# A delta rule prepared a step early, with one transfer for both directions' blocks, and second attention's sums in pairs

## The edit

In the delta rule the two directions' `mt` and `xq` become halves of common tiles, and one transfer moves a diagonal block of both. The difference of decays is made by ScalarE as a rectified sum for each head instead of by VectorE as a minimum, followed by a drain and the exponential; it, the spreading of the decays and the product kk are made one step earlier. v and k are transposed for step t at the end of turn t, k_state and rest come a turn earlier than they did, and the order of each engine is changed to fit; of the block inversion, the part of size 4 comes after the first state update instead of before it. In the second attention the sums of squares are made for two tiles at a time, into two groups of 32 partitions, and the inverse roots are split into two fp32r parts (64 partitions each) that one fp32r matmul adds and spreads, where it was an fp32 matmul. The core of the diff:

```diff
     def sp_delta(sp):
 
         sp.wait_ge(d_y, 1)
         for u in range(2):
-            sp.dma_start(scr_in[u], uu[0:LANES, :]).then_inc(d_cut[u], 16)
-        for u in range(2):
-            sp.wait_ge(d_cut[u], 16)
-        back = [scr_out[u].rearrange("w (r l) (a b) -> l a (w r) b", l=NBLK, b=BASE) for u in range(2)]
+            sp.dma_start(scr_in[u], uu[0:LANES, :]).then_inc(d_cut, 16)
+        sp.wait_ge(d_cut, 32)
+        cells = scr_in.rearrange("u (r l) (a b) -> l a (u r) b", l=NBLK, b=BASE)
+        back = scr_out.rearrange("u w (r l) (a b) -> l a (u w r) b", l=NBLK, b=BASE)
         for n in range(STEPS):
             for u in range(2):
-                cut_blocks(sp, n, u)
+                sp.wait_ge(d_mt[u], n + 1)
+            for bl in range(NBLK):
+                src, k = diagonal(lowers[n % 2], bl)
+                sp.dma_start(cells[bl, 0:k, :, 0:k], src).then_inc(d_cut, 16)
+            sp.wait_ge(d_cut, 32 + 16 * NBLK * (n + 1))
+            sp.wait_ge(d_y, n + 1)
             for u in range(2):
-                sp.wait_ge(d_cut[u], 16 + 16 * NBLK * (n + 1))
-                sp.wait_ge(d_y, n + 1)
                 blocks_of = (uu[0:LANES, :], raw[32:32 + LANES, :])[u]
                 sp.dma_start(blocks_of, scr_in[u]).then_inc(d_in, 16)
             sp.wait_ge(d_y, n + 2)
             sp.wait_ge(d_yout, 32 * (n + 1))
             for u in range(2):
                 sp.wait_ge(d_cleared[u], n + 1)
-                for bl in range(NBLK):
-                    dst, k = diagonal(delta[u]["xq"][n % 2], bl)
-                    sp.dma_start(dst, back[u][bl, 0:k, :, 0:k]).then_inc(d_x0[u], 16)
+            for bl in range(NBLK):
+                dst, k = diagonal(inverses[n % 2], bl)
+                sp.dma_start(dst, back[bl, 0:k, :, 0:k]).then_inc(d_x0, 16)
...
 
         def spread_decay(n, u):
             wait(pe, d_grow[u], n + 1)
-            wait(pe, d_xt[u], L * (n - 1))
+            if n >= 2:
+                wait(pe, d_xt[u], L * (n - 2) + L - 1)
...
+        each(spread_decay, 0)
+        each(kk, 0)
         for t in range(STEPS + 2):
-            ahead, inner, outer = t < STEPS, 1 <= t <= STEPS, t >= 2
-            if outer:
-                each(k_state, t - 2)
+            inner, outer = 1 <= t <= STEPS, t >= 2
             if inner:
-                each(turn_kv, t - 1)
-            if ahead:
-                each(spread_decay, t)
+                each(qk, t - 1)
             if outer:
                 each(solve, t - 2)
+                each(outputs, t - 2)
             if inner:
-                each(qk, t - 1)
-            if ahead:
-                each(kk, t)
+                each(level_product, t - 1, 0)
+                each(level_update, t - 1, 0)
             if outer:
-                each(outputs, t - 2)
-            for lv in range(L):
-                if inner and lv == L - 1:
-                    last_product(t - 1)
-                    last_update(t - 1)
-                elif inner:
-                    each(level_product, t - 1, lv)
-                    each(level_update, t - 1, lv)
-                if outer and lv == 0:
-                    each(state_step, t - 2)
+                each(state_step, t - 2)
+            if inner:
+                each(level_product, t - 1, 1)
+                each(level_update, t - 1, 1)
+                each(k_state, t - 1)
+                last_product(t - 1)
+            if t + 1 < STEPS:
+                each(spread_decay, t + 1)
+            if inner:
+                last_update(t - 1)
+            if t < STEPS:
+                each(turn_v, t)
+                each(turn_k, t)
+            if t + 1 < STEPS:
+                each(kk, t + 1)
...
     def act_delta(act):
-        def kv_tokens(n, u):
-            d = delta[u]
-            wait(act, d_turn[u], n + 1)
+        def v_tokens(n, u):
+            wait(act, d_turn[u], 2 * n + 1)
             wait(act, d_xr[u], n - 1)
-            act.activation(d["vt"][n % 2][:, :], ps[0:C, 4 * u + 1, :], ACT.Copy).then_inc(d_vt[u], 1)
+            act.activation(delta[u]["vt"][n % 2][:, :], ps[0:C, 4 * u + 1, :], ACT.Copy).then_inc(d_vt[u], 1)
...
+        def decay_diff(n, u):
+            dec = delta[u]["dec"][n % 2]
+            wait(act, d_gbc[u], n + 1)
+            wait(act, d_qkd[u], n - 1)
+            cc, h = chunk(n, u), head0(n)
+            for r, sl in enumerate(head_slices(C)):
+                act.activation(dec[:, sl], ps[0:C, 4 * u + 2, sl], ACT.Relu, scale=-1.0,
+                               bias=tok_cum[:, u, cc, h + r:h + r + 1])
+
         def exp_diff(n, u):
             dec = delta[u]["dec"][n % 2]
-            wait(act, d_darg[u], n + 1)
-            cc, h = chunk(n, u), head0(n)
+            cc, h = chunk(n, u), 8 * u + head0(n)
             for r, sl in enumerate(head_slices(C)):
-                last = act.activation(dec[:, sl], dec[:, sl], ACT.Exp, bias=tok_eb[:, u, cc, h + r:h + r + 1])
+                last = act.activation(dec[:, sl], dec[:, sl], ACT.Exp, scale=-1.0,
+                                      bias=tok_b[:, cc, h + r:h + r + 1])
             last.then_inc(d_dec[u], 1)
...
+        each(decay_diff, 0)
+        act.drain()
+        each(exp_diff, 0)
+        each(exp_decay, 0)
         for t in range(STEPS + 2):
-            if 1 <= t <= STEPS:
-                each(kv_tokens, t - 1)
+            inner = 1 <= t <= STEPS
             if t >= 2:
                 each(new_values, t - 2)
-            if t < STEPS:
-                each(exp_diff, t)
-                each(exp_decay, t)
-            if 1 <= t <= STEPS:
+            if inner:
                 for lv in range(L):
                     each(product_out, t - 1, lv)
+            if t + 1 < STEPS:
+                each(decay_diff, t + 1)
+            if t < STEPS:
+                each(v_tokens, t)
+                each(k_tokens, t)
+            if t + 1 < STEPS:
+                act.drain()
+                each(exp_diff, t + 1)
+                each(exp_decay, t + 1)
...
         for t in range(STEPS + 2):
             ahead, inner, outer = t < STEPS, 1 <= t <= STEPS, t >= 2
-            if outer:
-                each(rest, t - 2)
             if ahead:
-                each(decay_diff, t)
+                each(lower, t)
             if inner:
                 each(decayed_qk, t - 1)
             if outer:
                 each(decayed_values, t - 2)
-            if ahead:
-                each(lower, t)
-            if outer:
                 each(add_output, t - 2)
             if inner:
                 each(inverse_next, t - 1, 0)
             if ahead:
                 block_begin(t)
-                for b in (2, 4):
-                    block_right(b)
-                    block_left(b)
+                block_right(2)
+                block_left(2)
             if outer:
                 each(state_next, t - 2)
             if inner:
                 each(inverse_next, t - 1, 1)
             if ahead:
+                block_right(4)
+                block_left(4)
                 block_right(8)
             if inner:
                 each(inverse_next, t - 1, 2)
             if ahead:
                 block_left(8)
                 block_turned()
+            if inner:
+                each(rest, t - 1)
...
-        def sums(n):
-            m = n % 8
-            pe.wait_ge(f_sq, n + 1)
-            if n == 8:
+        def sums(pair):
+            m = pair % 4
+            pe.wait_ge(f_sq, 2 * pair + 2)
+            if pair == 4:
                 pe.wait_ge(f_root, 1)
             for h in range(2):
-                mm = pe.matmul(ps[0:16, 4 + h, 0:HT], win64[:, 14 - 2 * m:30 - 2 * m],
-                               fox_sq[n % 2][:, h * HT:(h + 1) * HT], start=(m == 0), stop=(m == 7))
+                for u in range(2):
+                    mm = pe.matmul(ps[32 * u:32 * u + 32, 4 + h, 0:HT], fox_win[:, 14 - 2 * m:46 - 2 * m],
+                                   fox_sq[u][:, h * HT:(h + 1) * HT], start=(m == 0), stop=(m == 3))
             mm.then_inc(f_used, 1)
...
-            dve.reciprocal(fox_inv[0:16, :], fox_root[:, :]).then_inc(f_inv, 1)
+            dve.reciprocal(fox_root[:, :], fox_root[:, :])
+            dve.drain()
+            dve.tensor_copy(fox_inv[0:64, :], fox_root[:, :])
+            dve.drain()
+            dve.tensor_tensor(fox_inv[64:128, :], fox_root[:, :], fox_inv[0:64, :].bitcast(F32), ALU.subtract
+                              ).then_inc(f_inv, 1)
```

More of the change, by code:

```diff
@@ L252, in dsb @@
         return place(name, shape, F32, at)
+    inverses = [dsb("b", f"xq{v}", [C, 4 * W4]) for v in range(2)]
+    lowers = [dsb("b", f"mt{v}", [C, 2 * W4]) for v in range(2)]
     delta = []
@@ L261, in build_program @@
         d["vn"] = dsb("d", f"vn{u}", [C, GH * P])
-        d["xq"] = [dsb("b", f"xq{u}{v}", [C, 2 * W4]) for v in range(2)]
+        d["xq"] = [t[:, 2 * u * W4:2 * (u + 1) * W4] for t in inverses]
```

(91 more changed lines are left out.)

2 lines of the change are left out of this document (removed).

## The computation

```python
def chunk_gated_delta_rule(q, k, v, g, beta):
    ...
    g = jnp.cumsum(g, axis=-1)
    decay = jnp.exp(jnp.where(tri, g[..., :, None] - g[..., None, :], -jnp.inf))
    kk = jnp.einsum("bnhid,bnhjd->bnhij", k, k)
    lmat = jnp.where(strict, beta[..., :, None] * kk * decay, 0.0)
    a = lmat + jnp.eye(CHUNK, dtype=lmat.dtype)
    rhs = jnp.concatenate([v * beta[..., None], k * (beta * jnp.exp(g))[..., None]], axis=-1)
    sol = lax.linalg.triangular_solve(a, rhs, left_side=True, lower=True, unit_diagonal=True)
    ...
    def step(S, inp):
        qk_c, qd_c, kd_c, u_c, w_c, gl_c = inp
        v_new = u_c - jnp.einsum("bhcd,bhde->bhce", w_c, S)
        o_c = (jnp.einsum("bhcd,bhde->bhce", qd_c, S)
               + jnp.einsum("bhij,bhje->bhie", qk_c, v_new))
        S = S * gl_c[..., None, None] + jnp.einsum("bhcd,bhce->bhde", kd_c, v_new)
        return S, o_c
...
def fox_attention(h, w_q, q_gain, w_out, k, v, c):
    q = rms_norm((h @ w_q).reshape(B, T, B_HEADS, HEAD_DIM), q_gain)
```

## The kernel as it stood

| what | before |
|---|---|
| median of 3 runs | 2848.96 us |
| lowest to highest | 2848.72 to 2849.84 us |
| the profiled execution: its time, its span | 2849.58 us, 2847.8 us |
| PE, DVE, ACT, POOL busy | 94%, 50%, 34%, 38% |
| mean granted TensorE clock | 0.97 |
| stretch of the delta rule | about 240 to 582 us |
| stretch of the second attention's projections | about 2130 to 2310 us |

### One profiled run, no edit

The page is one execution under the profiler, slowest core; times in us unless marked ns, Lnnn a source line. Parts: engine busy times, 40 slices in busy tenths (PEclk is TensorE's granted clock), DMA queues, the critical chain, the costliest instruction groups (busy, mean ns, idle before and its releaser), DMA issues.

```text
span 2847.8 us, 47923 instructions
## 1 busy us (share of the span) xinstructions
PE 2665.1 (94%) x17739; PEld 2299.0 (81%) x17739; DVE 1409.7 (50%) x2088; ACT 974.7 (34%) x1732; POOL 1086.0 (38%) x564
## 2 busy tenths in 40 slices
PE   6995788899999999999899899999999999999998
PEld 5884788877897778888769569999998886777876
DVE  4764665603335653323779547345366224545532
ACT  4652223224322332222433663222233256422222
POOL 3332334233444444444437124444444311444443
PEclk8996888899999999999999999999999999999999
DMA  2220000022222222222212002222222210222222
GB/s 98 75 75 8 11 13 12 18 93 86 89 96 81 96 94 92 96 95 89 89 38 72 4 9 89 89 89 89 89 89 75 67 38 2 74 94 90 96 92 92
DMA packets 88906, 198.12 MB, mean 70 GB/s; under 512 B 38172, under 2 KB 40270, under 8 KB 88760
## 3 DMA queue, kind: packets, MB, share of 16 engines
q1 hardware_dynamic: 84964, 192.72, 20.5%
q10 hardware_dynamic: 3796, 3.38, 0.4%
HBM read 192.24 MB, written 3.82 MB: 69 GB/s over the span
## 4 chain that ended last, share of the span: by engine, by line
issue 55%; POOL 13%; PE 13%; DVE 7%; POOLq 3%; SPq 3%; ACT 2%; DVEq 1%; DMA 1%; ACTq 0%
POOL wl L487 12%; PE ps L523 7%; SPq L1232 2%; POOLq L2346 2%; PE ps L1269 2%; DVE work L2249 1%; DVE top L2246 1%; DVE cout L1018 1%; SPq L1259 1%; PE ps L2002 1%; POOL xbl L2355 1%; DMA raw<-block_in 1%; DMA block_in<-mt 0%; PE ps L915 0%; ACT dec L1496 0%
## 5 line engine op out<-in xcount | busy, mean ns | idle before, releaser
L487 POOL TENSOR_TENSOR wl<-wraw,wh 128x1024 fp32r<-128x1024 f32 x353 | 877.1, 2485 | 1227.3 <-ACT wh L479 1227.2
L479 ACT ACTIVATE wh<-wraw 128x1024 fp32r<-128x1024 f32 x353 | 372.3, 1055 | 608.2 <-PE ps L523 511.1
L523 PE MATMUL ps<-xah,wh 128*128 128x264 f32 (+1 forms) x2672 | 503.7, 329 | 24.0 <-ACT xah L852 14.2
L523 PE MATMUL ps<-xah,wl 128*128 128x264 f32 (+1 forms) x2672 | 488.8, 323 | 0.0
L523 PE MATMUL ps<-xal,wh 128*128 128x264 f32 (+1 forms) x2672 | 486.6, 322 | 0.0
L523 PEld LDWEIGHTS ps<-xah,wh 128*128 128x128 f32 x2672 | 405.6, 190 | 88.4 <-issue 29.9
L523 PEld LDWEIGHTS ps<-xah,wl 128*128 128x128 f32 x2672 | 404.7, 189 | 41.5 <-issue 0.8
L523 PEld LDWEIGHTS ps<-xal,wh 128*128 128x128 f32 x2672 | 402.4, 188 | 40.7
L671 DVE TENSOR_TENSOR res<-res,stage 128x512 f32 (+3 forms) x112 | 81.8, 730 | 442.0 <-ACT stage L587 442.0
L523 PE MATMUL ps<-xbh,wh 128*128 128x264 f32 (+1 forms) x1392 | 274.2, 337 | 16.2 <-POOL wl L487 15.6
L523 PE MATMUL ps<-xbl,wh 128*128 128x264 f32 (+1 forms) x1392 | 269.5, 333 | 0.0
(11 more groups left out here) (363 smaller groups left out, 3025.0 us busy)
## 6 DMA issues: line engine op xcount, KB each, us to landing
wraw<-in_w SPq DMA_DIRECT2D x353, 512.0 KB, 3.2
res<-in_x SPq DMA_DIRECT2D x4, 528.0 KB, 6.1
res<-in_x ACTq DMA_DIRECT2D x1, 2048.0 KB, 7.9
out<-res SPq DMA_DIRECT2D x1, 2048.0 KB, 7.0
block_in<-mt SPq DMA_DIRECT2D x120, 4.0 KB
xq<-block_out SPq DMA_DIRECT2D x120, 8.0 KB
block_out<-yy SPq DMA_DIRECT2D x20, 56.0 KB
cossin<-in_cossin ACTq DMA_DIRECT2D x1, 528.0 KB
```

The lines of the kernel that those rows point to most:

```text
L479: act.activation(wh[:, s * DM:(s + 1) * DM], wraw[:, s * DM:(s + 1) * DM], ACT.Copy).then_inc(hi_done, 1)
L487: pool.tensor_tensor(wl[:, s * DM:(s + 1) * DM], wraw[:, s * DM:(s + 1) * DM], wh[:, s * DM:(s + 1) * DM].bitcast(F32), ALU.subtract).then ...
L523: mm = pe.matmul(ps[:, 2 * s + h, 0:width], ws[:, s * DM + kk * P:s * DM + (kk + 1) * P], x[:, at:at + width], start=(h not in [o[0] for o ...
```

## Expected

The prediction took SyncE's issues and the loop over several engines to hold the delta rule step, with TensorE's order binding after the change. 2849 less 30 (delta rule) less 12 (second attention) gave 2807 us, range 2788 to 2830.

## On the chip

The edit saved 2.1% of the run time.

The changed kernel takes 2788.94 us (2788.55 to 2793.29), where the kernel before takes 2848.84 us in the same comparison: ratio 0.9787, 95% interval 0.9776 to 0.9799, or 59.9 us less. The profiled execution has a span of 2786.8 us, against 2847.8 us.

What follows compares the result with a forecast made beforehand.

Steps and rivals of the forecast that it cites:

- the delta rule at 30 us: Delta rule: 3 us saved over some 8 full steps, 24 us, plus about 6 us from the first steps; 30 us.
- the second attention at 12 us: Second attention, TensorE busy throughout: spreads save 8 us and sums 4 us, all of which reaches the end.
- The trains of issues: Delta rule, SyncE: trains of 14 cuts and 14 placements halve, saving about 3.5 us and 3 us per step.
- The strongest way to the other side: Delta rule: common transfers issue twice as long, ScalarE's differences delay lower; step 35 us, total 2857 us; slower had chance 0.04.
- The step at 30 us: Delta rule: a steady step goes from 33 to 30 us, with TensorE's own order then binding.
- From the first level product to block_turned: Delta rule step, first level product to next block_turned: 22.6 us becomes 21, as k_state moves into TensorE's wait.
- `k_state`, priced at 3.6 us: Delta rule, TensorE: k_state, 3.6 us, moves into the 5.1 us wait ahead of the last product.
- From block_turned to the first level product: Delta rule step, block_turned to the first level product, which waits for the placements: 11 us becomes about 9.
- The four parts given for it: Delta rule, after block_turned: rest 2.2 us, solve 2, copies and decayed values about 2, outputs 3.6.
- ScalarE's differences: Delta rule, ScalarE: eight differences, about 2.3 us, as its eight exponentials take, fit before the next lower.
- The spreads in fp32r: Second attention: 16 spreads holding TensorE 0.76 us each take about a third in fp32r, saving 8 us.
- The paired sums: Second attention: 16 sums made in pairs save up to 8 us if column groups overlap, none otherwise; entered as 4 us.

## Review

### Why the prediction was right in direction and too small

The measured 2788.94 us lies 18 us below the 2807 us that were forecast, at the very edge of the range of 2788 to 2830. The direction and the way of working were right; both parts were priced too low, the delta rule at 30 us where it gave 38.9, the second attention at 12 us where it gave 19.9.

**The main cause.** A step of the delta rule was held by two ways that took nearly the same time, and the change shortens both. One goes through SyncE: 14 placements of inverted blocks and 14 cuts of the next lower matrix, issued one after another. The other goes through TensorE, ScalarE and VectorE, from the last product of the inverse over transposes, spread, exponentials and lower to that same next cut. In the kernel before they meet: in one step the placements end at 431.33 us, the other direction's lower matrix is done at 431.3, and the first cut goes out at 431.37; over all its steps the first cut follows the last placement by 0.04 to 0.9 us. To shorten one alone leaves the other standing: with the new order alone the cut still follows by 0.04 or 0.05 us, though in the step looked at its matrix is ready 5 us earlier, and with the common transfers alone SyncE stands idle for 1.9 to 4.7 us in each of the eight full steps, until the matrix comes.

| kernel | delta rule, us | a step, mean of eight, us |
|---|---|---|
| before | 562.5 | 32.4 |
| new order, separate transfers | 565.4 | 32.0 |
| common transfers, old order | 539.9 | 30.0 |
| both | 523.6 | 27.7 |

(The delta rule is measured from GpSimd's first weight split to its 28th, a step from the second to the last of the ten lower matrices, 266.31 to 525.49 us before and 262.50 to 484.35 us with both, each in one profile.) So the common transfers are worth 22.6 us of the delta rule without the new order and 41.8 us with it, and the new order is worth nothing without them and 16.3 us with them. In the times of the whole kernel it is the same: the new order with separate transfers took 2832.62 us, 18.3 us less than before, and all of that is from the second attention that it carried along; the common transfers alone took 2828.54 us, 22.4 us less.

**The trains of issues.** The forecast was that a transfer for both directions takes no longer to issue, and each train shrinks by half. Right: the median issue of a cut went from 426 to 430 ns, of a placement from 430 to 446 ns, with twice the bytes. The strongest way to the other side, issues twice as long, did not come about. The Trainium skill, in "DMA: Bandwidth & Descriptors", section "Issuing engines are not separate DMA queues", says that the time a sequencer takes to initiate a transfer is usually small beside the transfer. For a single cut the trace does not speak against it (some 0.43 us to issue, and the last of a train landed 1.3 us after its issue began), but in a row the issues add up: 14 cuts took 7.2 us.

**The step at 30 us: this term was mis-sized, and it is the largest miss.** It was forecast that with both ways shortened TensorE's order would bind, and it does: one line of its products has 43.5% of the chain of waits, and VectorE waited for the cut blocks in two places, 6.5 us in all, where it had waited in ten for 27.1 us. But the step became 27.7 us and not 30. It was forecast in two stretches, parted by block_turned, the end of the block inversion on VectorE. From the first level product to block_turned 21 us were forecast, and it took 18.5 to 19.1 us in all eight steps (for example 327.11 to 345.79). Most of that error is `k_state`, priced at 3.6 us as in the kernel before. That was its time at half clock, behind the wait for VectorE: with the wait gone, its 16 products take 1.91 us, and the 16 of the last product 0.66 us in place of 1.08. From block_turned to the first level product 9 us were forecast. The four parts given for it add up to 9.8, but rest and solve overlap; it took 10.2 us in two of the eight steps and 8.6 or less in the others. The two at 10.2 us make most of the outputs at half clock, and the next step shows the usual 8.6 us from block_turned at 345.79:

```profile
350.72 0.44 PE L1380 MATMUL ps<-qd,state 128*128 128x106 f32 x2 [1.53 <-DVE rr L1576]
...
354.35 1.66 PE L1262 MATMUL ps<-xq,ob 106*106 106x106 f32 x16
```

The starting point was also off: the two stretches of the one step that was read, 11 and 22.6 us, add up to 33.6 and were taken as 33, where the mean over eight steps was 32.4. Eight steps gave 37 us instead of 24 (8 times 32.4 less 27.7), the first step 3.8 us instead of the 6 forecast for the first steps, and the stretches ahead of the first and behind the last lower matrix became 0.7 and 1.5 us longer, so the delta rule gave 38.9 us, not 30.

**ScalarE's differences.** The forecast was that the eight of them fit ahead of the next lower. Nearly: they and the exponentials behind them stand in the chain with 3.3% each, but with the minimum back on VectorE the kernel took 2797.97 us, so the place on ScalarE is the better one by 7 to 9 us.

**The second attention.** 12 us were forecast, 19.9 came. The spreads in fp32r were forecast to give 8 us; 0.55 us each over 16 is 8.8 us. The paired sums were entered at 4 us, half of what full overlap would bring, as the forecast did not choose between overlap and none; the overlap is full, 1.02 us for a pair where one sum took 0.99, so 8 pairs give 7.7 us. Two small terms were left out. The first group of 8 weight loads behind each spread holds TensorE 0.97 us in place of 1.07, which is 1.6 us over 16. And the group ahead of a sum takes 1.18 us until the sum starts (2210.60 to 2211.78) where a group takes 0.97 or 0.98 otherwise; with 8 sums fewer that is another 1.6 us. Together that is 19.7 us, added up from single rows.

**The clock.** In the kernel before the granted clock fell to half behind the wait ahead of the last product (0.61 over the 8.3 us from 416.7), and in the changed kernel most steps run at 0.94 to 1.00. The Trainium skill says in "TensorE: Matmul & The Clock Gate", section "What's actually happening", that the gate passes clock pulses by how busy TensorE has been recently; the trace agrees. Yet with needless products put into that wait in the kernel before the mean clock of the delta rule rose from 0.85 to 0.90 and the time did not move (2848.53 against 2850.96 us). That fits a slow stretch hidden by the way through SyncE, but the needless products cost time of their own and did not keep the clock up in every step, so it is not shown. In the changed kernel the clock seems to count, as TensorE sets the pace: steps of 260 or 261 products took 27.2 and 27.6 us at a mean clock of 1.00, and 28.9 us at 0.94, nearly all of it in the outputs (5.3 us with most of them at half clock, 3.6 us at full). That is read from one trace and was not tested. It was not separated either which part of the new order gives its 16 us, the early spread and exponentials or the earlier k_state and rest.

### What to carry to other kernels

Where a step is a ring over several engines, look for a second ring of the same length before pricing a change: here the new order was worth nothing alone and 16 us once the common transfers were in. Count the issues of many small transfers as work of the engine that issues them, and carry several buffers' pieces in one transfer where their layout can be made common. And take no duration from a stretch at half clock for a place where the engine won't have waited: k_state's 3.6 us was 1.9 us.

### What the runs showed of the hardware

A strided transfer of 8 KB took as long for SyncE to issue as one of 4 KB (median 430 against 426 ns), one of 16 KB nearly as long as one of 8 KB (446 against 430 ns). Two fp32 matmul streams into separate groups of 32 PSUM partitions overlapped fully: 8 loads of 32 columns in 1.02 us, where 4 loads of 16 columns into one group took 0.99. And the clock fell in one step behind a wait of only 1.53 us: TensorE went on at 321.85 us, the clock was 1.00 until 323.1, and then 0.56 over the next 3.9 us, in windows of the changed kernel:

```profile
321.80:323.10 1.30, 1.25 (x11) 1.28 (x12) 0.50 (x1) 0.00 (x0) 1.30 (x3) 1.00 0.37 32
323.10:327.00 3.90, 3.90 (x23) 3.90 (x22) 0.60 (x1) 0.00 (x0) 1.80 (x3) 0.56 0.14 14
```

In the next step the same wait of 1.53 us was followed by no drop: the clock was 1.00 from 351.0 to 354.5 us. Of the five waits of 1.53 us at this place in the trace, two were followed by outputs of 5.3 us and three by outputs of 3.6 us.
